# Modulation rows, gates through memory and GpSimd's bias rows at the seams of a two-layer flow backbone

### What is the reference?

```python
def adaln(cond, w, b):
    m = jax.nn.silu(cond) @ w + b                      # w: 1024 x 6144
    return jnp.split(m[:, None, :], 6, axis=-1)

def modulate(x, g, shift, scale):
    return rmsnorm(x, g) * (1.0 + scale) + shift

for l in range(2):
    sh1p, sc1p, g1p, sh2p, sc2p, g2p = adaln(cond_ctx, mod_w[l], mod_b[l])
    sh1s, sc1s, g1s, sh2s, sc2s, g2s = adaln(c, mod_w[l], mod_b[l])
    hp, hs = modulate(xp, norm_mix[l], sh1p, sc1p), modulate(xs, norm_mix[l], sh1s, sc1s)
    # l == 0: Fourier mixer and neighbourhood attention (12 heads, a relative bias), l == 1: pooling and RWKV-7
    xp, xs = xp + g1p * mixer(hp), xs + g1s * mixer(hs)
    hp, hs = modulate(xp, norm_ffn[l], sh2p, sc2p), modulate(xs, norm_ffn[l], sh2s, sc2s)
    # l == 0: dense SwiGLU, l == 1: top-2 of 8 expert SwiGLU
    xp, xs = xp + g2p * ffn(hp), xs + g2s * ffn(hs)
# rmsnorm of both streams at the end
```

### What was edited?

It has three parts. The ten bias rows of the modulation block are issued in the Fourier block, with the first two late loads put ahead of all sixteen. In the last attention pair, and at the end of the feed-forward block, each modulation row is summed by four products into the four quarters of one bank (one for each stream and half), copied to SBUF, and, for shift and scale, turned into columns by four transposes. The gates are no longer spread by products: four partitions of the copied row are stored to memory, and SyncE loads them back with a broadcast over 128 partitions; the first reader of the mixer's gate waits for that load.

```diff
@@ -132,6 +132,9 @@
         R.dispatch = nc.dram_tensor("dispatched_rows", [DISPATCH * P, D], F32).ap()
         R.expert_rows = nc.dram_tensor("expert_rows", [DISPATCH * P, D], F32).ap()
         R.rows_cleared = R.sem("rows_cleared")
+        R.gates_in = R.early_sem("gates_in")
+        R.gate_rows = nc.dram_tensor("gate_rows", [4, 2 * D], F32).ap()
+        R.next_gates_stored, R.next_gates_in = R.sem("next_gates_stored"), R.sem("next_gates_in")
         R.w_out_in = [[R.sem(f"w_out{l}_in{n}") for n in range(len(OUT_PIECES[l]))] for l in range(2)]
         R.x_loaded, R.mod_small = R.early_sem("x_loaded"), R.early_sem("mod_small_loaded")
         R.mod_loaded = [R.early_sem(f"mod_w_loaded{s}") for s in range(KT)]
@@ -161,6 +164,37 @@
 def const(R, name):
     a, b = CONSTS[name]
     return R.I["consts"][:, a:b]
+
+
+def row_sums(R, ones, sums, bank, col):
+
+    for c in range(2):
+        for h in range(2):
+            q = 2 * c + h
+            mm = R.nc.tensor.matmul(bank[32 * q:32 * q + 32, :], ones[:, 0:32], sums[:, c, col + h * BANK:col + (h + 1) * BANK], start=True, stop=True)
+    return mm
+
+
+def turned_rows(R, rows, bank):
+
+    for i in range(4):
+        mm = R.nc.tensor.transpose(bank[:, i * P:(i + 1) * P], rows[:, i * P:(i + 1) * P], R.ident[:, :])
+    return mm
+
+
+def columns_of(bank, h):
+
+    return bank.rearrange("p (i c h x) -> p i c h x", i=4, c=2, h=2)[:, :, :, h, 0]
+
+
+def gate_rows_out(R, sp, rows, which, stored):
+
+    sp.dma_start(R.gate_rows[which].rearrange("(q n) -> q n", q=4), rows[0:P:32, :]).then_inc(stored, 16)
+
+
+def gate_rows_in(R, sp, to, which, landed):
+
+    sp.dma_start(to[:, :, :], R.gate_rows[which].rearrange("(c n) -> c n", c=2).partition_broadcast(P)).then_inc(landed, 16)
 def prologue(R):
@@ -262,7 +296,7 @@
 EARLY_SUMS = 4
-def modulation(R, ahead, spread):
+def modulation(R, ahead):
@@ -292,8 +326,6 @@
                 pool.wait_ge(R.late_cleared, 1)
                 for c in range(2):
                     pool.dma_start(R.late[0:1, c, :], R.I["mod_b"][0:1, 2 * D:6 * D]).then_inc(R.late_biased, 16)
-                pool.wait_ge(R.mod_loaded[KT - 1], 16)
-                spread(pool)
             @block.tensor
             def _(pe):
@@ -381,7 +413,7 @@
                 with slots:
                     modulation_buffers(R, sb2)
                     prologue(R)
-                    modulation(R, ahead=lambda sp: fourier_loads(R, sp), spread=lambda pool: bias_rows(R, pool, range(0, 10)))
+                    modulation(R, ahead=lambda sp: fourier_loads(R, sp))
                 R.MT = sb1("mixed_by_channel0", [P, KT, TOK])
                 w_out, sb2 = local(R)
                 with w_out:
@@ -466,8 +498,10 @@
             @block.gpsimd
             def _(pool):
-                bias_rows(R, pool, range(10, ROWS * ROWS))
-                for u in range(EARLY_SUMS // 4 + 2):
+                late_load(R, pool, 0)
+                late_load(R, pool, 1)
+                bias_rows(R, pool, range(ROWS * ROWS))
+                for u in range(2, EARLY_SUMS // 4 + 2):
                     late_load(R, pool, u)
             @block.tensor
@@ -611,10 +645,11 @@
         A = R.late
         ones = sb("late_ones", [P, P])
-        set_ones, late_cols, gates_copied = R.early_sem("late_ones_set"), R.early_sem("late_columns_summed"), R.early_sem("late_gates_copied")
-        gate_summed = R.early_sem("late_gate_summed")
-
-        gates = [(first + h * BANK, c, to, h) for first, to in ((0, R.mix_gate), (3 * D, R.ffn_gate)) for c in range(2) for h in range(2)]
+        set_ones, late_turned = R.early_sem("late_ones_set"), R.early_sem("late_rows_turned")
+        late_summed = R.early_sem("late_rows_summed")
+
+        rows, rows_copied = R.late_w[:, 0, :].rearrange("p (i n) -> p i n", i=4), R.early_sem("late_rows_copied")
+        gates_stored = R.early_sem("gates_stored")
         def bias_loads(sp, j):
             sp.dma_start(bias[:, j % 2, :, :, :], R.bias_rows.rearrange("p (j n) -> p j n", j=PAIRS)[:, j, :]
@@ -649,6 +684,12 @@
                             qkv_load(R, sp, m, j + 2)
                     if j == LAST - 1:
                         ahead(sp)
+                for which, place in ((0, 0), (1, 3)):
+                    sp.wait_ge(rows_copied, place + 1)
+                    gate_rows_out(R, sp, rows[:, place, :], which, gates_stored)
+                sp.wait_ge(gates_stored, 32)
+                gate_rows_in(R, sp, R.mix_gate, 0, R.gates_in)
+                gate_rows_in(R, sp, R.ffn_gate, 1, R.gates_in)
                 sp.wait_ge(stored, 32 * PAIRS)
             @block.gpsimd
@@ -697,36 +738,22 @@
                 for i in range(12):
                     project(i, 0)
-                def columns(i, half):
-
-                    for k in range(4 * half, 4 * half + 4):
-                        for c in range(2):
-                            at, col = (i * KT + k) * 2 + c, (1 + i) * D + k * P
-                            mm = nc.tensor.matmul(R.B[7][:, at:at + 1], A[:, c, col:col + P], ones[:, 0:1], start=True, stop=True)
-                    mm.then_inc(late_cols, 1)
-
-                def gate_row(i):
-                    col, c, _, _ = gates[i]
-                    if i >= 2:
-                        pe.wait_ge(gates_copied, i - 1)
-                    nc.tensor.matmul(R.B[5 + i % 2][:, :], ones[:, :], A[:, c, col:col + BANK], start=True, stop=True).then_inc(gate_summed, 1)
-
                 def modulate(slot):
                     if slot == 0:
                         pe.wait_ge(set_ones, 1)
-                        pe.wait_ge(R.late_done, 4 * KT)
+                        pe.wait_ge(R.late_done, 8 * KT)
                         pe.wait_ge(dve_done, dve_at(f"v.{LAST}"))
-                    if slot == 6:
-                        pe.wait_ge(R.late_done, 8 * KT)
-                    if slot in (0, 1):
-                        columns(0, slot)
-                    elif slot < 6:
-                        gate_row(slot - 2)
-                    elif slot < 8:
-                        columns(1, slot - 6)
-                    else:
-                        gate_row(slot - 4)
+                        for i in range(3):
+                            row_sums(R, ones, A, R.B[5 + i], i * D).then_inc(late_summed, 1)
+                    elif slot == 4:
+                        pe.wait_ge(rows_copied, 1)
+                        row_sums(R, ones, A, R.B[5], 3 * D).then_inc(late_summed, 1)
+                    elif slot == 5:
+                        pe.wait_ge(rows_copied, 3)
+                        for i in (1, 2):
+                            mm = turned_rows(R, rows[:, i, :], R.B[5 + i])
+                        mm.then_inc(late_turned, 1)
                 def turned_keys(j):
@@ -810,12 +837,10 @@
             @block.scalar
             def _(act):
-                def gate_rows(which):
-
-                    for i in which:
-                        _, c, to, h = gates[i]
-                        act.wait_ge(gate_summed, i + 1)
-                        nc.scalar.activation(to[:, c, h * BANK:(h + 1) * BANK], R.B[5 + i % 2][:, :], ACT.Copy).then_inc(gates_copied, 1)
+                def copied_rows(i):
+
+                    act.wait_ge(late_summed, i + 1)
+                    nc.scalar.activation(rows[:, i, :], R.B[(5, 6, 7, 5)[i]][:, :], ACT.Copy).then_inc(rows_copied, 1)
                 def queries(j):
                     act.wait_ge(projected, proj_at("q", j))
@@ -851,14 +876,14 @@
                         if t == 2 and j < LAST:
                             keys(j + 1)
                         if j == LAST:
-                            gate_rows({1: (0, 1, 2, 3), 2: (4, 5)}.get(t, ()))
+                            for i in ((0,), (1, 2), (3,))[t]:
+                                copied_rows(i)
                         act.wait_ge(pe_done, pe_at(f"pt{t}.{j}"))
                         if t:
                             act.wait_ge(pe_done, pe_at(f"pv{t - 1}.{j}"))
                         elif j:
                             act.wait_ge(pe_done, pe_at(f"pv2.{j - 1}"))
                         nc.scalar.activation(PT[:, :, 0:n], R.PS[:, 2:4, 0:n], ACT.Copy).then_inc(act_done, act_inc(f"pt{t}.{j}"))
-                gate_rows((6, 7))
                 out(LAST)
             @block.vector
@@ -926,11 +951,12 @@
                         if t == 0:
                             next_sum()
-                dve.wait_ge(late_cols, 4)
-                shift, scale = (R.B[7][:, i * 2 * KT:(i + 1) * 2 * KT].rearrange("p (k c) -> p k c", c=2) for i in range(2))
-                weight = R.VT[:, 32:32 + KT].unsqueeze(2).broadcast_to([P, KT, 2])
-                nc.vector.scalar_tensor_tensor(out=R.scale_col[:, 1, :, :], in0=scale, scalar=1.0, in1=weight, op0=ALU.add, op1=ALU.mult)
-                nc.vector.tensor_copy(R.shift_col[:, 1, :, :], shift)
+                dve.wait_ge(late_turned, 1)
+                for h in range(2):
+                    ks = slice(4 * h, 4 * h + 4)
```

(89 more changed lines are left out.)

### Where does the old version spend its time?

How to read it: one execution, slowest core, us unless ns; L and a number is a source line. 1 busy time by engine, 2 the same in 40 slices (tenths; PEclk the granted TensorE clock), 3 DMA queues, 4 the chain that set the end, 5 groups by cost and what they waited for, 6 DMA issues and landing times. The chain is left out here.

```text
span 1624.5 us, 32451 instructions
## 1 busy us (share of the span) xinstructions
PE 1436.1 (88%) x12863; PEld 1160.0 (71%) x12863; DVE 1151.1 (71%) x1501; ACT 738.2 (45%) x1130; POOL 264.7 (16%) x278
## 2 busy tenths in 40 slices
PE   4679999799999998889999997688999999999981
PEld 1446667799999997566666666577788888888860
DVE  1149973699777736586777787663788988888974
ACT  3112323532323233452452452243677877777862
POOL 4331110422222220111101101012010111110111
PEclk8789998899999988999999998797999999999995
DMA  9696652387766412201011010044989999999983
GB/s 327 206 354 209 214 191 52 111 273 244 242 198 223 158 44 80 72 21 44 28 30 44 8 45 4 21 160 153 380 341 403 364 365 363 367 385 392 367 290 142
DMA packets 157419, 321.47 MB, mean 198 GB/s; under 512 B 13155, under 2 KB 104629, under 8 KB 151157
## 3 DMA queue, kind: packets, MB, share of 16 engines
q1 hardware_dynamic: 129590, 200.79, 34.4%
q0 software_dynamic: 26416, 114.28, 20.4%
q10 hardware_dynamic: 1296, 4.72, 0.7%
HBM read 298.63 MB, written 24.25 MB: 199 GB/s over the span
## 5 line engine op out<-in xcount | busy, mean ns | idle before, releaser
L3240 DVE TENSOR_TENSOR gate_up_low<-expert_gate_up,gate_up_high 128x1408 fp32r<-128x1408 f32 x107 | 168.8, 1621 | 22.0 <-ACT gate_up_high L3164 21.5
L3064 PE MATMUL banks<-gate_up_high,gathered_split 128*128 128x512 f32 (+1 forms) x432 | 166.7, 386 | 7.6 <-issue 4.0
L3066 PE MATMUL banks<-gate_up_high,gathered_split 128*128 128x512 f32 (+1 forms) x432 | 163.8, 379 | 0.0
L3065 PE MATMUL banks<-gate_up_low,gathered_split 128*128 128x512 f32 (+1 forms) x432 | 163.1, 378 | 0.0
L3164 ACT ACTIVATE gate_up_high<-expert_gate_up 128x1408 fp32r<-128x1408 f32 x107 | 143.9, 1374 | 28.4 <-PE banks L3066 18.7
L3236 DVE TENSOR_TENSOR down_low<-front,down_high 128x1024 fp32r<-128x1024 f32 x99 | 119.0, 1221 | 52.2 <-ACT down_high L3157 52.1
L3157 ACT ACTIVATE down_high<-front 128x1024 fp32r<-128x1024 f32 x99 | 102.4, 1052 | 78.2 <-PE banks L3066 61.3
L1368 DVE SCALAR_TENSOR_TENSOR mod_sums<-next_mod_w,silu_cond,mod_sums 128x2048 f32<-128x2048 f32 x48 | 125.5, 2661 | 2.0 <-DMA mod_sums<-in_mod_b 2.0
L1217 PE MATMUL banks<-ffn_in_high,gate_up_w_high 128*128 128x384 f32 x352 | 119.3, 339 | 4.6 <-DVE ffn_in_low L1349 4.6
L1219 PE MATMUL banks<-ffn_in_high,gate_up_w_low 128*128 128x384 f32 x352 | 119.0, 338 | 0.0
L1218 PE MATMUL banks<-ffn_in_low,gate_up_w_high 128*128 128x384 f32 x352 | 118.9, 338 | 0.0
(11 more groups left out here) (464 smaller groups left out, 3281.2 us busy)
## 6 DMA issues: line engine op xcount, KB each, us to landing
front<-in_moe_w_down POOLq DMA_DIRECT2D x99, 512.0 KB, 5.7
expert_gate_up<-in_moe_w_up SPq DMA_DIRECT2D x57, 704.0 KB, 8.6
expert_gate_up<-in_moe_w_gate SPq DMA_DIRECT2D x57, 704.0 KB, 9.4
next_mod_w<-in_mod_w POOLq DMA_DIRECT2D x24, 1024.0 KB, 5.2
late_w<-in_mod_w POOLq DMA_DIRECT2D x16, 1024.0 KB, 5.4
mixed_by_channel<-in_moe_w_up SPq DMA_DIRECT2D x19, 704.0 KB, 9.7
mixed_by_channel<-in_moe_w_gate SPq DMA_DIRECT2D x19, 704.0 KB, 8.9
front<-in_ffn_w_gate SPq DMA_DIRECT2D x22, 512.0 KB, 6.2
```

The lines of the kernel that those rows point to most:

```text
L3064: nc.tensor.matmul(out, a[0], b[0], start=first, stop=False)
L3065: nc.tensor.matmul(out, a[0], b[1], start=False, stop=False)
L3066: return nc.tensor.matmul(out, a[1], b[0], start=False, stop=last)
L3240: v.tensor_tensor(WL[:, u % SPLIT, :], raw[u % RAW], WH[:, u % SPLIT, :], ALU.subtract).then_inc(low, 1)
```

### What were the times without the change?

| | us |
|---|---|
| median of 3 runs | 1624.6 (1623.58 to 1625.85) |
| span of the profiled execution | 1624.5 |
| TensorE busy in it | 1436.1 (88%) |
| VectorE busy | 1151.1 (71%) |
| ScalarE busy | 738.2 (45%) |
| GpSimd busy | 264.7 (16%) |

### What happened to the run time?

The edit saved 1.5% of the run time.

The changed kernel takes 1601.9 us (median of 4 runs, 1597.0 to 1602.7) against 1624.4 us before: a ratio of 0.985, 95% interval 0.983 to 0.987, 22.6 us less. The forecast was 1594.5 us with a range of 1587 to 1604.

| stretch | before, us | after, us | difference |
|---|---|---|---|
| start to the first Fourier product | 47.2 | 42.4 | -4.8 |
| Fourier products to the first attention products | 27.5 | 34.6 | +7.2 |
| to the values of the last attention pair (VectorE's copy) | 155.2 | 156.3 | +1.1 |
| last pair, to the first activation of the next block | 28.3 | 20.3 | -8.0 |
| output product and feed-forward, to the first gated product | 325.4 | 326.8 | +1.4 |

A forecast was written before the change was run, and what follows sets the result against it. The prediction took three seams, where the next stage waits for work it does not need, to cost the time. Gains of 9 + 4 + 17 = 30 us, from 1624.4 us before, gave 1594.5 us, range 1587 to 1604.

The forecast's parts named there:

- first step: The first seam's forecast: 9 us gained at the ends of the modulation block and of the Fourier block.
- third seam: End of the feed-forward block: row sums move under the residual adds, gates travel in DMA, gaining 16 to 17 us.
- second seam: Last attention pair: transposes wait behind modulation products; row sums need fewer products, gaining 4 of 5 us.
- first seam: Modulation and Fourier block ends: Fourier products begin near 41 us, most of TensorE's later 5.9 us wait goes; 9 us gained.
- way to a slower kernel: Compressed loads starve the first pairs and SyncE, awaiting stored gate rows, holds both block ends: 1630 us; slower given 0.03.

### Why the time fell inside the stated range, and where the first step failed

**The main cause of the gain** is the end of the feed-forward block. Before the change 32 one-column products and eight wide gate products ended 18.5 us after the last write of layer 1's input (602.2 to 620.7), and layer 1 began 19.5 us after it. Summed as rows, with the gates spread by DMA, the same work lies under the residual adds, and layer 1 begins 0.6 us after the write. This part alone on the kernel before took 1606.1 us against 1625.8, 19.7 us less (ratio 0.988, interval 0.986 to 0.990). The row sums and stored gates of the last attention pair gave another 7.4 to 8.0 us, and moving the bias rows gave nothing.

**The third seam, this end of the feed-forward block, was forecast at 16 to 17 us, and came to 19.7.** The mechanism was right and the size low. The prediction left 2 us behind the input for eight transposes and four short VectorE operations; they run beside the last writes, and layer 1 begins 0.6 us behind. It counted up to the end of the gate products (620.7) and left out the last copy and the block end, 1.0 us more (621.7). The stretch up to that last write also became 0.9 us shorter (from the first gated product 18.6 us before, 17.8 after): the 24 transposes of the next input took 4.2 us at a granted clock of 0.65 of full speed, where they had taken 5.4 at 0.50.

**The second seam, the last attention pair, was forecast at 4 us, and came to 7.4 to 8.0.** From the copy of the values to the next block it took 28.3 us before and 20.3 after. Adding this part to the kernel with only the feed-forward part changed took 7.4 us off (1606.1 to 1598.7). The prediction priced the last third of the pair and said that the first stays as it is. It did not: from the copy of the values to the pair's first transposes of probabilities it took 5.0 us (229.9 to 234.9) and now 3.4 (233.3 to 236.8); the second third, up to the next such transposes, took 8.0 us and now 6.6, and the last third, up to the third ones, 11.1 and now 6.1. Row sums are cheap, as four products into the four quarters of a bank take about the time of one wide product: three rows, twelve products of 512 columns, took 2.8 us, where eight gate products of the same 512 columns took 9.2 us at the end of the feed-forward block before, partly at the lower clock. At the full clock two gate products took 1.9 us in the last pair before, and four row products 1.06 us, about 3.5 times less for each product. The Trainium skill, "TensorEngine Tiling (Array Packing)", Overview, Theoretical Speedup, gives up to 4 times where the small dimension is at most 32; the 3.5 times measured here agree with that.

**Part of the second seam's gain is TensorE's clock**, which the prediction did not price. By stretch (us: busy time and instruction count of each engine, granted clock as a share of 2.4 GHz, DMA share, GB/s), two stretches of the last pair before:

```profile
234.00:240.00 6.00, 6.00 (x19) 3.52 (x19) 1.98 (x3) 1.15 (x4) 0.00 (x0) 0.50 0.00 0
248.00:253.00 5.00, 5.00 (x21) 3.46 (x22) 1.17 (x5) 0.26 (x1) 0.00 (x0) 0.50 0.00 0
```

and two after:

```profile
233.00:239.00 6.00, 6.00 (x61) 2.70 (x60) 2.01 (x6) 1.47 (x3) 0.00 (x0) 1.00 0.08 23
245.00:251.00 6.00, 1.82 (x20) 1.27 (x18) 3.18 (x10) 2.43 (x7) 0.00 (x0) 1.00 0.01 3
```

Before, TensorE ran one-column products from 230.6 and from 244.5, and both times the granted clock fell from 2.4 to 1.2 GHz while they ran. So it did at the end of the feed-forward block: it stood at 1.00 from 583.6 to 590 and at 0.50 from 596 to 602, with one-column products running from 586.8 to 595.9. In what followed in the pair, two gate products took 3.5 and 3.6 us, and two of the same at the full clock 2.0 and 1.9: 3.2 of the 8.0 us by this estimate. With row sums the clock stayed at its full level until 251. No run separates the clock from the products themselves, so that the one-column products brought it down is likely and not shown.

**The first seam, the ends of the modulation block and of the Fourier block, was forecast at 9 us of gain and gave none.** This is the step that failed. The prediction saw that the Fourier products would start near 41 us, and they do, at 42.4 instead of 47.2. It read TensorE's 5.9 us of waiting at the end of the Fourier block as a wait for GpSimd's queue, expected most of it to go once two late loads were issued ahead of the rows, and took 2 us off for transfers squeezed into less time. That wait did not go; it grew to 13.7 us. With the bias rows and late loads alone moved, the kernel took 1627.5 us against 1625.8 (interval of the ratio 0.9997 to 1.0018); with the other two parts kept and the rows and loads put back it took 1598.7, against 1601.9 for the changed kernel. Two things stand in the way:

1. *A block ends when GpSimd's last transfer has landed, not when its queue is issued.* Before, the last load of the Fourier block went out at 68.9, took 5.1 us to land, and the attention opened 0.6 us after. So the 5.9 us were the landing of that load. In the changed kernel it was 70.6, 6.0 and 0.4 us. With four rows and three loads of SyncE moved into the attention block, it went out at 53.4 and landed 16.3 us later, at 69.7, and the attention block opened at 70.6, though every engine had been waiting since 63.8. The first block end fits: before, the tenth bias row landed at 46.4 and the Fourier products began at 47.2; without rows there they began 0.3 us after ScalarE's last write. No run took the last load alone away, so this rests on the traces. The end of a GpSimd row in the timeline is the end of its issue and says nothing of the landing. The Trainium skill, "Perfetto Trace Analysis", DMA Instruction — SWDGE (GPSIMD), says the same: such a row ends when the descriptors are written, not when the data has moved. These rows of 0.6 us beside landings of 5 to 16 us agree.
2. *The sixteenth bias row stands still until the fifteenth has landed.* It stood still for 13.8 us in the changed kernel, 11.8 with the rows and late loads alone moved, and 13.05 with three of SyncE's loads taken out of the block; with twelve rows in the block nothing stood still. In the changed kernel the fifteenth row landed at 69.3 and the sixteenth went out at 69.8; with the rows alone moved it was 67.5 and 68.0, without the three loads 67.2 and 67.8. A plain limit on transfers under way, with a place free at each landing, does not fit: in the changed kernel the first row had landed at 51.6 and the fourteenth at 65.5. What is counted, and why the row waits for the last landing, stays open.

**The transfers limit this seam as well.** The move puts 16 rows, three late loads and the first pair's weights into one stretch. The next view is of the changed kernel, by stretch (us: busy time and instruction count of each engine, granted clock as a share of 2.4 GHz, DMA share, GB/s):

```profile
36.00:42.00 6.00, 1.29 (x12) 0.42 (x4) 3.76 (x13) 3.83 (x9) 0.00 (x0) 0.79 0.00 1
42.00:48.00 6.00, 5.61 (x12) 3.17 (x13) 0.27 (x1) 0.09 (x1) 5.19 (x8) 0.64 0.65 213
48.00:54.00 6.00, 6.00 (x20) 3.57 (x19) 4.87 (x4) 0.49 (x1) 6.00 (x8) 1.00 1.03 316
54.00:60.00 6.00, 6.00 (x32) 5.11 (x31) 0.00 (x0) 2.54 (x6) 1.97 (x3) 1.00 0.99 225
60.00:66.00 6.00, 3.33 (x13) 1.95 (x12) 0.00 (x0) 1.66 (x4) 0.00 (x0) 1.00 0.88 222
```

From 36 to 42 us, where the rows used to go out, the DMA engines now idle; from 48 to 60 they are full, and from 54 to 60 they move only 225 GB/s, while the small rows land. Before, the stretch from 36 to 42 us stood at 0.97. So the change moved this traffic out of a gap that was free into one that was not. When the standstill was taken away (four rows later) the attention began 6.8 us sooner and the next block after it 3.4 us sooner (250.3 against 253.7), with longer waits for weights taking most of the rest (the second pair waited 9.7 us instead of 7.1); the total was 1597.9 us, about the same as with the rows put back, 1598.7. The Trainium skill, "DMA: Bandwidth & Descriptors", Issuing engines are not separate DMA queues, states that transfers of all issuing engines run on the same 16 DMA engines and interleave. The trace agrees: SyncE's three weight loads took 13.3 us to issue before, with six of GpSimd's rows beside them, and 19.7 us with fifteen.

**The way to a slower kernel that the prediction named** was starved first pairs and SyncE holding both block ends for the stored gate rows. SyncE held neither: in the last pair it issued the gates' broadcast at 250.7 and 251.1, before the last value products, and at the end of the feed-forward block at 592.1 and 592.5, 6 us before the last write. The first pairs were not starved either: the second pair waited 7.1 us for its weights before and 7.1 after. It waited longer, 9.7 and 11.9 us, only in the kernels that issued four rows at the start of the attention block.

**The sum was 30 us and the result 22.6.** The misses pulled against each other: 9 us too much at the first seam, where the trace shows 2.3 us lost by the start of the attention, and 3 to 4 us too little at each of the others. That the time lies inside the stated range is in part luck: with 4 and 17 us at the other two seams and 2.3 us lost at the first, as it came, an estimate from these numbers is 1605.7 us, outside it.

### What carries over to other kernels?

Work that only later stages need should be summed in a form that fits beside other work (a row in four quarters of a bank, 1 us) and must not stand behind the last write of a block. Before moving transfers out of a block whose end they hold, look at the DMA share of the stretch they leave and of the one they enter, and ask what will hold the next end: for GpSimd's queue, whose transfers had landed each time before the next block opened, count from its last landing. Price each seam through to the next wait on data, not to the next block.

### What did the runs show of the hardware?

- The attention block opened 0.3 to 0.9 us after the landing of GpSimd's last transfer in all eight kernels traced. That landing took 5.1 to 6.3 us for 1 MB issued at 67.9 us or later, and 15.7 and 16.3 us for the same 1 MB issued at 53.5, with the DMA engines 0.99 to 1.03 busy from 54 to 60 us. SyncE's loads do not hold a block that way: with four rows issued later, its last load of the Fourier block went out at 69.2 and took 3.8 us to land, and the attention opened at 70.1.
- GpSimd issued fifteen bias rows of 192 KB behind two loads of 1 MB at 0.8 us each and stood still for 11.8 to 13.8 us ahead of the sixteenth, in the three kernels that had all sixteen in the block. The sixteenth went out about 0.5 us after the fifteenth had landed.
- A megabyte of gates spread by a DMA broadcast over 128 partitions landed in 4.4 us and the second in 6.7 us in the last attention pair, with no engine at work for it but 0.3 and 0.4 us of SyncE's issue.
- The granted clock of TensorE fell to 1.2 GHz in both runs of one-column products of the last pair, and stayed at 2.4 GHz with row sums in their place.
